# mLSTM gates from combined block weights, with the gate chain placed beside q, k and the S5 gate

**Profiler page.** How to read it: one execution, slowest core, us unless ns; L and a number is a source line. 1 busy time by engine, 2 the same in 40 slices (tenths; PEclk the granted TensorE clock), 3 DMA queues, 4 the chain that set the end, 5 groups by cost and what they waited for, 6 DMA issues and landing times.

```text
span 2041.7 us, 32458 instructions
## 1 busy us (share of the span) xinstructions
PE 1873.6 (92%) x11488; PEld 1468.2 (72%) x11488; DVE 1053.3 (52%) x2374; ACT 949.1 (46%) x1780; POOL 1268.6 (62%) x724
## 2 busy tenths in 40 slices
PE   8999999999999998999999999988988887778777
PEld 7999889999999996899998876885542332222222
DVE  3222553222422385532247864648876677667764
ACT  5444645444544455654457342455444445344443
POOL 7888656888788874288868841368643444444342
PEclk9999999999999998999999999899999999999999
DMA  7666434655556653165554431349999999999997
GB/s 245 185 185 184 154 127 138 184 183 185 176 184 185 185 162 107 51 179 185 184 165 135 139 99 42 114 155 388 421 421 421 421 421 418 422 421 419 421 421 291
DMA packets 98126, 486.11 MB, mean 238 GB/s; under 512 B 11872, under 2 KB 12896, under 8 KB 65008
## 3 DMA queue, kind: packets, MB, share of 16 engines
q1 hardware_dynamic: 60304, 213.30, 33.7%
q0 software_dynamic: 36864, 268.45, 31.8%
q10 hardware_dynamic: 864, 3.15, 0.4%
HBM read 483.81 MB, written 1.05 MB: 237 GB/s over the span
## 4 chain that ended last, share of the span: by engine, by line
PE 67%; DMA 15%; DVE 8%; ACT 6%; issue 3%; POOL 1%; DVEq 0%; ACTq 0%; POOLq 0%
PE ps L168 17%; PE ps L170 17%; PE ps L169 17%; DMA arena<-uv_tab,arena 15%; PE ps L2305 9%; DVE arena L2464 2%; ACT arena L2220 1%; POOL arena L2355 1%; PE ps L1584 1%; PE ps L2028 1%; PE ps L1955 1%; ACT split L202 1%; ACT L2205 1%; ACT L2212 0%; ACT arena L2216 0%
## 5 line engine op out<-in xcount | busy, mean ns | idle before, releaser
L512 POOL TENSOR_TENSOR split<-raw,split 128x1024 fp32r<-128x1024 f32 x364 | 871.4, 2399 | 374.7 <-ACT split L202 366.1
L202 ACT ACTIVATE split<-raw 128x1024 fp32r<-128x1024 f32 x398 | 420.5, 1059 | 612.7 <-PE ps L170 612.7
L168 PE MATMUL ps<-xs,split 128*128 128x256 f32 (+1 forms) x2272 | 649.9, 286 | 4.2 <-DVE arena L1235 2.1
L169 PE MATMUL ps<-xs,split 128*128 128x256 f32 (+1 forms) x2272 | 641.5, 282 | 0.0
L170 PE MATMUL ps<-xs,split 128*128 128x256 f32 (+1 forms) x2272 | 641.2, 282 | 0.0
L2305 PE MATMUL ps<-arena 128*128 128x512 f32 x1024 | 500.4, 621 | 117.7 <-ACT arena L2220 117.7
L2355 POOL DMA_INDIRECT arena<-uv_tab,arena x256 | 276.3, 1079 | 349.4 <-PE ps L2305 323.5
L2305 PEld LDWEIGHTS ps<-arena 128*128 128x128 f32 x1024 | 180.6, 192 | 428.3 <-ACT arena L2220 279.9
L168 PEld LDWEIGHTS ps<-xs,split 128*128 128x128 f32 x2272 | 431.5, 190 | 21.3 <-issue 14.6
L170 PEld LDWEIGHTS ps<-xs,split 128*128 128x128 f32 x2272 | 432.1, 190 | 0.0
L169 PEld LDWEIGHTS ps<-xs,split 128*128 128x128 f32 x2272 | 429.7, 189 | 2.1 <-issue 1.7
(11 more groups left out here) (373 smaller groups left out, 1984.5 us busy)
## 6 DMA issues: line engine op xcount, KB each, us to landing
raw<-wstream SPq DMA_DIRECT2D x402, 512.0 KB, 3.6
arena<-uv_tab,arena POOLq DMA_INDIRECT x256, 15.2
arena<-small SPq DMA_DIRECT2D x1, 1291.0 KB
arena<-xT SPq DMA_DIRECT2D x1, 1024.0 KB, 5.5
arena<-keys ACTq DMA_DIRECT2D x1, 1024.0 KB, 7.1
arena<-rows ACTq DMA_DIRECT2D x1, 512.0 KB, 4.4
raw<-rows ACTq DMA_DIRECT2D x1, 512.0 KB, 8.0
out<-raw ACTq DMA_DIRECT2D x1, 512.0 KB, 7.7
```

The lines of the kernel that those rows point to most:

```text
L168: pe.matmul(out, w_hi, x_hi, start=start, stop=False, **kw)
L169: pe.matmul(out, w_hi, x_lo, start=False, stop=False, **kw)
L202: act.activation(parts_of(k, m)[0], raw_slot(k, m), ACT.Copy).then_inc(k.hi_done, 1)
L512: pool.tensor_tensor(lo, raw_slot(k, n), hi.bitcast(F32), ALU.subtract).then_inc(k.lo_done, 1)
```

**Timings so far.**

| | before |
|---|---|
| time, median of 3 runs | 2040.3 us (2039.66 to 2040.41) |
| the profiled execution's own time | 2043.48 us |
| its span in the trace | 2041.7 us |
| mean granted TensorE clock | 0.986 |
| TensorE (PE) busy | 1873.6 us, 92% |
| VectorE (DVE) busy | 1053.3 us, 52% |
| ScalarE (ACT) busy | 949.1 us, 46% |
| GpSimd (POOL) busy | 1268.6 us, 62% |
| chain that ended last | PE 67%, DMA 15%, DVE 8%, ACT 6%, issue 3%, POOL 1% |

**Task.**

```python
def s5_branch(u, ...):                # states from an associative scan, then
    y = gelu(y)
    return y * sigmoid(y @ w_glu + b_glu)

def mlstm_branch(xm, z, conv_w, conv_b, wq, wk, wv, w_if, b_if, norm_g, skip):
    xc = silu(causal_depthwise_conv(xm, conv_w, conv_b))
    q = blockdiag(xc, wq)
    k = blockdiag(xc, wk)
    v = blockdiag(xm, wv)
    gates = concatenate([q, k, v], axis=-1) @ w_if + b_if      # (3072, 8)
    log_i = gates[..., :H]
    log_f = log_sigmoid(gates[..., H:])
    ...
    # per head: decays from cumulative sums of log_f, scores q.k weighted by them, times v,
    # divided, gated with sigmoid(z), normalized
y_s = s5_branch(...) @ w_ssm_out
y_m = mlstm_branch(...) @ w_ml_out
mixed = sigmoid(g_s) * y_s + sigmoid(g_m) * y_m
```

**Patch.** The block-diagonal weights are multiplied into the gate matrix ahead of time. The host lays out `w_if` so that every partition holds the four rows of its block (24 x 32 values a partition, without arithmetic, 384 KB in all); ScalarE issues its load in the stick-breaking stage, and VectorE does three multiplications of 128x256, one addition and two reductions on it during the projection that follows. What results are two sets of eight 128x8 weights, one that acts on `xc` (q and k together) and one on `xm`. The gates are then 16 matmuls on inputs: eight on `xm` before the last S5 states, eight on `xc` behind them, in PSUM bank 4. The q and k products come behind the gates, in a ring of four banks instead of five; the forget rows are moved after the sixth of them, and ScalarE's part of the gate chain stands between its third and fourth q copy. The v products with tokens along the columns, their eight copies and the 24 old gate matmuls are gone. On VectorE the gate chain stands before the S5 gate's products instead of behind them. `vt` of the first span is made before the first S5 output packet, the other two behind it.

```diff
...
...
@@ -833,6 +833,8 @@
...
             add(n)
+            if n == 1:
+                beside_dve(dve)
         for c in range(late):
...
@@ -1154,7 +1156,24 @@
...
-def stick_breaking(k, block, gain):
+def gate_weights(k, dve):
+
+
+    dve.wait_ge(k.w_if_in, 16)
+    for m, name in enumerate(("wq", "wk", "wv")):
+        w = k.small[name].rearrange("p (c j) -> p c j", c=DC)
+        k.dve(dve.tensor_tensor(k.w_if[:, m], k.w_if[:, m], w.unsqueeze(3).to_broadcast([P, DC, 4, 2 * ML_H]), ALU.mult))
+    k.dve.settle(dve)
+    half = k.w_if[:, 0].rearrange("p c j o -> p (c j o)"), k.w_if[:, 1].rearrange("p c j o -> p (c j o)")
+    k.dve(dve.tensor_tensor(half[0], half[0], half[1], ALU.add))
+    k.dve.settle(dve)
+    for i, m in enumerate((0, 2)):
+        k.dve(dve.tensor_reduce(k.w_gate[:, i], k.w_if[:, m].rearrange("p c j o -> p c o j"), AX_X, ALU.add))
+    k.dve.settle(dve)
+    dve.engine_nop().then_inc(k.w_gate_made, 1)
+
+
+def stick_breaking(k, block, gain, ins):
...
@@ -1189,6 +1208,9 @@
...
         for h in range(SB_H + 1):
+            if h == 8:
+                act.wait_ge(k.gains_made, 1)
+                act.dma_start(k.w_if, ins["w_if"]).then_inc(k.w_if_in, 16)
             if h < SB_H:
...
@@ in stick_breaking @@
-                   [lambda act: None, lambda act: s5_table(k, act, 0)])
+                   [lambda act: None, lambda act: s5_table(k, act, 0)], beside_dve=lambda dve: gate_weights(k, dve))
@@ -1672,12 +1694,12 @@
...
     ec, es = k.s5_ec, k.s5_es
-    q_all, k_all, v_ring = es[:, DC:2 * DC, :], ec[:, 4:4 + DC, :], ec[:, 12:16, :]
+    q_all, k_all = es[:, DC:2 * DC, :], ec[:, 4:4 + DC, :]
     k.arena.at = k.states_at
...
     az, cs, mx, bb = take(TOK), take(TOK), take(TOK), take(TOK)
-    gf, cp = ps[:, 0, 0:TOK], ps[:, 5, 0:TOK]
+    gf, cp = ps[:, 5, 0:TOK], ps[:, 4, 0:TOK]
     k.arena.at = k.xc_end
...
@@ -1688,7 +1710,7 @@
...
     tiles, pg, po = k.in_tiles, AT["s5_glu"], AT["s5_out"]
-    glu_bank = (6, 7, 3, 4)
+    glu_bank = (6, 7, 3, 0)
     out_bank = (6, 7)
...
@@ -1696,16 +1718,30 @@
...
     part = lambda a, i, n=P: a[0:n, cols[i][0]:cols[i][0] + cols[i][1]]
-    w_if = sm["w_if"].rearrange("p (c m) -> p c m", c=24)
     R = slice(0, ML_H)
...
         act.wait_ge(k.s5_h, S5_C)
-        for c in range(DC):
+
+        def q_copied(c):
             act.wait_ge(k.ml_qkv, 2 * c + 1)
-            act.activation(q_all[:, c, :], ps[:, (2 * c) % 5, 0:TOK], ACT.Copy).then_inc(k.act_emptied, 1)
+            act.activation(q_all[:, c, :], ps[:, (2 * c) % 4, 0:TOK], ACT.Copy).then_inc(k.act_emptied, 1)
+
+        act.wait_ge(k.ml_gate, 1)
+        act.activation(g8[0:2 * ML_H, :], ps[0:2 * ML_H, 4, 0:TOK], ACT.Identity, bias=k.b_if[:, :]).then_inc(k.ml_act, 1)
+        act.preload_act_table_set(EXP_AND_LN)
+        for c in range(3):
+            q_copied(c)
+        act.wait_ge(k.ml_gf, 1)
+        k.act(act.activation(az[R, :], gf[R, :], ACT.Abs))
+        k.act.settle(act)
+        k.act(act.activation(az[R, :], az[R, :], ACT.Exp, scale=-1.0))
+        k.act.settle(act)
+        act.activation(az[R, :], az[R, :], ACT.Ln, bias=k.one_col[R, :]).then_inc(k.ml_act, 1)
+        for c in range(3, DC):
+            q_copied(c)
         act.preload_act_table(ACT.Sigmoid)
...
@@ -1717,15 +1753,7 @@
...
         act.activation(s, s, ACT.Sigmoid).then_inc(k.sig_made, 1)
-        act.wait_ge(k.ml_gate, 1)
-        act.activation(g8[0:2 * ML_H, :], ps[0:2 * ML_H, 5, 0:TOK], ACT.Identity, bias=k.b_if[:, :]).then_inc(k.ml_act, 1)
         act.preload_act_table_set(EXP_AND_LN)
-        act.wait_ge(k.ml_gf, 1)
-        k.act(act.activation(az[R, :], gf[R, :], ACT.Abs))
-        k.act.settle(act)
-        k.act(act.activation(az[R, :], az[R, :], ACT.Exp, scale=-1.0))
-        k.act.settle(act)
-        act.activation(az[R, :], az[R, :], ACT.Ln, bias=k.one_col[R, :]).then_inc(k.ml_act, 1)
         refill(k, act, po)
...
@@ -1777,13 +1805,7 @@
...
             dve.wait_ge(k.ml_qkv, 2 * c + 2)
-            dve.tensor_copy(k_all[:, c, :], ps[:, (2 * c + 1) % 5, 0:TOK]).then_inc(k.ml_kc, 1)
-
-        def v_copied(c):
-            dve.wait_ge(k.ml_qkv, 2 * DC + c + 1)
-            if c >= 4:
-                dve.wait_ge(k.ml_gv, c - 3)
-            dve.tensor_copy(v_ring[:, c % 4, :], ps[:, (2 * DC + c) % 3, 0:TOK]).then_inc(k.ml_vcopied, 1)
+            dve.tensor_copy(k_all[:, c, :], ps[:, (2 * c + 1) % 4, 0:TOK]).then_inc(k.ml_kc, 1)
...
@@ -1811,13 +1833,6 @@
...
             k_copied(c)
-        for c in range(4):
-            v_copied(c)
-        dve.wait_ge(k.tile_done, pg + 2)
-        for j in range(4):
-            gated(j)
-        for c in range(4, DC):
-            v_copied(c)
         dve.wait_ge(k.ml_act, 2)
...
@@ -1831,15 +1846,19 @@
...
         dve.tensor_tensor(bb[R, :], gf[R, :], mx[R, :], ALU.add).then_inc(k.ml_dve, 1)
-        dve.wait_ge(k.sig_made, 2)
-        s5_out(0)
-        s5_out(1)
-        for s in range(3):
-            vt_copied(s)
+        dve.wait_ge(k.tile_done, pg + 2)
+        for j in range(4):
+            gated(j)
+        vt_copied(0)
         dve.wait_ge(k.ml_cc, 1)
...
         last.then_inc(k.ml_dve, 1)
+        dve.wait_ge(k.sig_made, 2)
+        s5_out(0)
+        s5_out(1)
+        vt_copied(1)
+        vt_copied(2)
         s5_out(2)
...
@@ -1924,22 +1943,54 @@
...
     def _(pe):
+        def gates(m, src):
+            for c in range(DC):
+                if m == 0:
+                    pe.wait_ge(k.ml_xc, c + 1)
+                last = pe.matmul(ps[0:2 * ML_H, 4, 0:TOK], k.w_gate[:, m, c, :], src(c), start=(m == 1 and c == 0),
+                                 stop=(m == 0 and c == DC - 1), skip_group_check=True)
+            return last
+
+        pe.wait_ge(k.w_gate_made, 1)
+        pe.wait_ge(k.s5_bu_used, S5_C)
+        gates(1, lambda c: k.xm[:, c, 3:3 + TOK])
+        k.last_states()
+        gates(0, lambda c: xc[:, c, :]).then_inc(k.ml_gate, 1)
         pe.wait_ge(k.ml_bd, 3)
...
             m, c = n % 2, n // 2
-            if m == 0:
-                pe.wait_ge(k.ml_xc, c + 1)
             if n < 3:
                 tiles.wait_emptied(pe, (35, 34, 33)[n])
-            elif n < 5:
-                pe.wait_ge(k.s5_bu_used, S5_C)
-            elif n % 2:
-                pe.wait_ge(k.act_emptied, k.act_tiles + (n - 5) // 2 + 1)
-            else:
-                pe.wait_ge(k.ml_kc, (n - 5) // 2 + 1)
-            pe.matmul(ps[:, n % 5, 0:TOK], bd_qk[:, m, c, :], xc[:, c, :], start=True, stop=True).then_inc(k.ml_qkv, 1)
-            if n == 4:
-                k.last_states()
+            elif n >= 4 and n % 2 == 0:
+                pe.wait_ge(k.act_emptied, k.act_tiles + (n - 4) // 2 + 1)
+            elif n >= 4:
+                pe.wait_ge(k.ml_kc, (n - 4) // 2 + 1)
+            pe.matmul(ps[:, n % 4, 0:TOK], bd_qk[:, m, c, :], xc[:, c, :], start=True, stop=True).then_inc(k.ml_qkv, 1)
+            if n == 5:
+                pe.wait_ge(k.ml_act, 1)
+                pe.wait_ge(k.s5_y, 4)
+                pe.matmul(gf[R, :], k.ident[0:2 * ML_H, ML_H:2 * ML_H], g8[0:2 * ML_H, :], start=True, stop=True
+                          ).then_inc(k.ml_gf, 1)
+
+        def turned_v(s):
+            lo, n = spans[s]
+            for half in range(2):
+                if s:
+                    pe.wait_ge(k.ml_vtc, 2 * s + half - 1)
+                for c in range(4 * half, 4 * half + 4):
+                    last = pe.matmul(ps[0:n, 1 + half, (c % 4) * P:(c % 4 + 1) * P], k.xm[:, c, 3 + lo:3 + lo + n],
+                                     bd_v[:, c, :], start=True, stop=True)
+                last.then_inc(k.ml_vt, 1)
+
+        def s5_out(n):
+            if n == 0:
+                pe.wait_ge(k.s5_yg, 4)
+            wait_packet(k, pe, po + n)
+            for i in range(2):
+                if n:
+                    pe.wait_ge(k.dve_emptied, k.dve_tiles + 2 * n + i - 1)
+                last = mm_packet(k, pe, po + n, ps[:, out_bank[i], 0:SEQ], kc=4, col=P * i)
+            last.then_inc(k.tile_done, 1)
...
@@ -1950,57 +2001,15 @@
...
             last.then_inc(k.tile_done, 1)
-
-        def gate(m, c, src):
-            return pe.matmul(ps[0:2 * ML_H, 5, 0:TOK], w_if[:, DC * m + c, :], src, start=(m == 0 and c == 0),
-                             stop=(m == 2 and c == DC - 1), skip_group_check=True)
-
-        def gate_v(c):
-            pe.wait_ge(k.ml_vcopied, c + 1)
-            gate(2, c, v_ring[:, c % 4, :]).then_inc(k.ml_gv, 1)
-
-        pe.wait_ge(k.s5_gelu, 4)
-        for c in range(DC):
-            if c >= 3:
-                pe.wait_ge(k.ml_vcopied, c - 2)
-            pe.matmul(ps[:, (2 * DC + c) % 3, 0:TOK], bd_v[:, c, :], k.xm[:, c, 3:3 + TOK], start=True, stop=True
-                      ).then_inc(k.ml_qkv, 1)
-            gate(0, c, q_all[:, c, :])
-            gate(1, c, k_all[:, c, :])
-            if c >= 2:
-                gate_v(c - 2)
-        gate_v(DC - 2)
-        pe.wait_ge(k.ml_vcopied, DC)
```

(51 more changed lines are left out.)

**Predicted.** The prediction took TensorE to bound the kernel where the change acts. Added 8.1 us less removed 19.8 us gave -11.7 us; with 0.9 us taken back it forecast 2029.5 us, range 2026.0 to 2033.8.

**Outcome.** Change in run time: -0.34%.

| | before | after |
|---|---|---|
| time, median of 8 runs each | 2041.16 us (2039.66 to 2042.86) | 2034.7 us (2029.52 to 2036.05) |
| ratio | 1 | 0.9966, 95% interval 0.9957 to 0.9974 |
| span of the profiled execution | 2041.7 us | 2031.6 us |
| its own time | 2043.48 us | 2033.37 us |
| mean granted TensorE clock | 0.986 | 0.986 |

By the ratio the change takes 6.9 us off (5.3 to 8.8 us); the two medians are 6.5 us apart.

A forecast was written before the change was run, and what follows sets the result against it.

The forecast's parts named there:

- what was taken back: Whole kernel: 0.9 us of the summed gain of 11.7 us given up for waits that had not been seen.
- The removed block: TensorE from 1225 to 1242: the v products and 24 gate matmuls all leave, 16.8 us removed.
- The gates on the path: Ahead of the S5 gate: 16 gate matmuls make q and k end near 1224.6 instead of 1219.2, 5.5 us added.
- The wait before the S5 output: Between S5 gate and output: TensorE has 2 us of turned products, VectorE's splits want about 4.2 us; 2.2 us idle.
- its worst case: TensorE's clock falls to 1.2 GHz near 1240, some 24 us of work doubles, about 2053 us; slower overall 0.03.
- The waits around the gate chain and the turned products: Before the heads: about 2 us of gate chain and about 1 us of waits around the turned products go.
- The sum up to the heads: From S5 states to heads: all terms added and removed, without the 0.4 us for the load, -12.1 us.
- The load and the combination of the weights: In the earlier stage: loading and combining the gate weights adds about 0.4 us.

**Why the prediction was wrong.**

It gave 2029.5 us with a range of 2026.0 to 2033.8 us; the kernel takes 2034.7 us. Of these 5.2 us, 0.9 us are the base: the forecast started from a median of 2040.3 us, and eight runs give 2041.16 us. The rest is the gain. Its direction was right, and so was the block that was to go; its size was not: 11.7 us were summed up (10.8 us after what was taken back), and the ratio gives 6.9 us.

**Main cause of the measured time.** Combining the gate weights makes the gain: one stretch of 17.0 us on the path (eight v products and 24 gate matmuls, TensorE 98% busy) becomes 16 gate matmuls. With that alone, in the old order, the kernel took 2033.2 us, 0.9959 of before. The new order should have added to it and added nothing that can be measured (0.9966 for the whole change), because what it won was given back in one place: TensorE waits 4.58 us for VectorE's gated products between the S5 gate and its output, and comes out of the wait with its clock at 1.2 GHz. With GpSimd kept off that stretch and the rest of the wait filled with dummy matmuls the same order took 2025.9 us, 0.9926. (The traced execution of the old order lost something to the clock as well, 1.6 us at its first q and k products. Without that it would need 40.2 us from the S5 states to the heads, an estimate from 41.78 less 1.57; the new order needs 41.1 us as it stands and 36.0 us with both repairs.)

**The removed block, forecast at 16.8 us: right.** It took TensorE from 1224.74 to 1241.73. In the old order with the combined weights 7.5 us of matmuls stood in its place, between the end of the S5 gate packets and the gate bias.

**The gates on the path, forecast at 5.5 us added ahead of the S5 gate: too much.** From the S5 states of the last group but one to the end of the S5 gate packets the kernel before took 19.9 us (1204.88 to 1224.74) and the changed one 23.6 us (1205.74 to 1229.33): 3.7 us added. The matmuls on `xm` did go where TensorE had waited and the first q and k products had stood, as forecast. About 0.9 us of the difference is that the four records of the last S5 states run beside gate matmuls, with starts 0.00 to 0.03 us apart, and so take no time of their own.

**The wait before the S5 output, forecast at 2.2 us idle: the step that failed.** It is 4.58 us. The four gated products were priced at some 1.05 us each. They take 1.12 us each in the kernel before, where GpSimd rests beside them. The change puts them right behind the S5 gate's end, where GpSimd works on the two low parts that the S5 gate's two packets release through ScalarE's high parts. A product of 0.42 us then took 1.01 us and a subtraction of 0.42 us took 2.47 us. With the two high parts moved behind the gated products both took 0.42 us again and the wait was 2.23 us, so this term was right but for GpSimd. By the Trainium skill, SBUF — State Buffer, section "Who interferes with whom", a VectorE instruction with two SBUF inputs contends with a GpSimd instruction that reads SBUF, and the one that comes second is blocked until the first ends. The trace agrees: the long subtraction begins 0.20 us after GpSimd's instruction of 2.38 us and ends 0.29 us behind its end, while copies out of PSUM beside GpSimd keep their 0.69 us.

**The clock, which the sum put at nothing and the prediction named only as its worst case: it came true in part.** It fell to 1.2 GHz at the end of the wait and cost the first output packet 2.3 us (5.28 us for 24 matmuls instead of 2.95), and in the second packet 1.5 us. It did not stay low for the 24 us of work that would have meant 2053 us. With the wait filled the first packet ran at 2.4 GHz in both kernels that had this (one traced execution of each), which shows the cause for it. For the second packet the wait is not the cause: it ran slow, too, with the wait filled, and in the old order. At the other end something came back: before, the clock was 0.84 from 1261 to 1303, after it was 0.96 over the 41 us that answer to it. So heads to the next norm is 96.9 us, against 97.4 before.

**The waits around the gate chain and the turned products, forecast to go with 3 us: too much as well.** The kernel before waits 0.57, 1.77 and 0.38 us there, 2.7 us in all. The changed kernel still waits 0.23 us ahead of the gate transposes and 0.86 us ahead of the heads, for VectorE's last copy of the turned v: 1.1 us.

**The sum up to the heads.** The forecast without the 0.4 us for the load is -12.1 us. With +2.4 for the longer wait, +2.3 for the slow packet and -1.8 for the cheaper gates it becomes -9.2 us. Measured between the S5 states and the heads: 49.57 to 41.11, -8.5 us. The 0.7 us between are mostly the 1.1 us of waits that stayed; 0.2 us the other way are the removed block (17.0 us), and 0.3 us the waits and the 0.55 us move of the forget rows that did leave (3.3 us, where 3 were forecast).

**The load and the combination of the weights, forecast at some 0.4 us: right to be small.** VectorE spends 5.1 us on them between two additions of an earlier stage, in which it otherwise waits; the changed kernel's trace is 0.86 us late ahead of them (at 835 us) and 0.86 us late behind them (at 873 us).

**What stays open.** The stage, up to the next norm, gives 9.0 us in the traces, and the ratio gives 6.9 us for the whole. Single executions differ by as much: the changed kernel's trace is 1.1 us late by 210 us, in a stage that the change doesn't touch, with a short stretch at 1.2 GHz at the very start that the others lack, and it is 2.0 us shorter than the trace before behind that norm, where the change touches nothing either. Whether such shifts explain the other 2 us wasn't tried. Nor is it known what lowers the clock in the second packet: with the old order it falls behind waits of 1.77 and 0.38 us, the kernel before has the same two waits and keeps its clock, and with both repairs it doesn't fall.

**What to carry to other kernels.**

When a chain is moved to where an engine "has nothing to do", ask what the event in front of it releases on every other engine: here the S5 gate packets released GpSimd's low parts, whose work in SBUF held up VectorE's products by 2.6 us. Price an instruction from rows with the same neighbours, not from rows in which they rest. A wait put in front of dense float32 matmuls can cost twice, once as idle time (4.58 us here) and once in the clock behind it (2.3 us), so fill or shorten the wait before you judge the reordering.

**What the runs showed of the hardware.**

- A GpSimd tensor_tensor on SBUF that has begun holds up a VectorE tensor_tensor with two SBUF inputs until it ends: 2.47 us instead of 0.42 us, and 1.01 us where GpSimd had only 0.74 us left. A VectorE copy out of PSUM beside it keeps its 0.69 us.
- The granted clock fell after a wait of 2.23 us. After a wait of 2.05 us it stayed at 2.4 GHz in the kernel before, and after one of 2.10 us in the same place it fell in the kernel with the old order, so that the first ten records of q and k took 4.10 us instead of 2.53 us. So the length of the last wait alone doesn't tell which it will be. By the Trainium skill, TensorE: Matmul & The Clock Gate, section "What's actually happening", the clock is set by how busy TensorE has been recently, between 1.2 and 2.4 GHz only. On the two levels the records agree, with matmuls of 256 columns 0.21 or 0.12 us apart and nothing between that lasts.
- Two matmuls with few output rows ran at the same time, where one writes PSUM partitions from 64 or 96 on and the other partitions 0 to 7. Timeline of the kernel after, the S5 states (32 weight columns) and the gates (8 weight columns):

```profile
1205.74 0.40 PE L1606 MATMUL ps<-arena 128*32 128x256 f32 x1
1205.76 0.40 PE L1950 MATMUL ps<-arena 128*8 128x272 f32 x1
1205.98 0.38 PE L1606 MATMUL ps<-arena 128*32 128x256 f32 x1
1205.99 0.39 PE L1950 MATMUL ps<-arena 128*8 128x272 f32 x1
```

The four pairs of either group start 0.00 to 0.04 us apart, and each pair takes 0.22 us. Gate records alone take that, too: thirteen of them follow in 2.80 us.
